# Attention sums carried out in two parts, background projections budgeted by columns, and two state-space steps moved to VectorE

## What was changed

The sums of a query group with more than 8 key blocks (Q of 3 and 2) are copied out and carried in two parts, for blocks 8 and up when block 8 is folded, and for blocks 0 to 7 when block 0 is; there are three `carry` buffers, and the folds of the low part wait for the copy of the high one. The background credit of a phase-0 step is computed from the columns of the step, less those of its folds and of its micro step. The squares of the gated norm (`sq`) and the bf16 copy of the scan's state (`prevb`) are issued by VectorE, at the places of the list where ScalarE had them.

```diff
+ blocks.append(dict(..., n_blocks=nblk,
+                    part=int(nblk > 8 and c < 8), closes=c == 0 or (nblk > 8 and c == 8)))
...
  def folds(seq, n, atleast):
      ready = [T for T in unfolded if T["n"] <= n - (3 if T["i"] >= 0 else 2)]
-     if len(ready) < atleast and not any(T["c"] == 0 for T in ready):
+     if len(ready) < atleast and not any(T["closes"] for T in ready):
          return
...
+ def room(T, folding, m):
+     w = 512 - T["q0"]
+     cols = 3 * w - 60
+     if folding:
+         cols -= 240 + sum(min(280, 532 - X["q0"]) for X in folding)
+     for n, c, g in m:
+         cols -= {"scores": 280, "yoff": 530, "state": 530, "diag": 600, "tr": 1100}.get(n, 0) if not idle(n, c) else 0
+     return cols
...
  if grp and ph == 0:
-     bg_step(S.bg_f, grp[0]["hp"], 2 * (512 - grp[0]["q0"]) + (512 if first else 0))
-     if queue:
-         run_micro(S.micro_f, queue.pop(0))
+     m = queue.pop(0) if queue else []
+     bg_step(S.bg_f, grp[0]["hp"], room(grp[0], S.folds, m) + (512 if first else 0))
+     run_micro(S.micro_f, m)
...
+ def carry_of(T):
+     return 2 * T["part"] if T["n_blocks"] > 8 else 1
...
  # TensorE, cum
- pe.wait_ge(*d_carry[T["u"]].at((T["hp"], T["Q"], 3)))
+ pe.wait_ge(*d_carry[carry_of(T)].at((T["hp"], T["Q"], 3)))
...
  # TensorE, fold_sums
+ if T["part"]:
+     pe.wait_ge(*part_out.at((hp, Q)))
...
- stop=(c == 0), skip_group_check=True)
+ stop=T["closes"], skip_group_check=True)
...
  # ScalarE's list: removed
- e.activation(out=prevbf[:, GS[g]], in_=prev[:, GS[g]], func=AF.Copy).then_inc(*prev_ready.up((c, g)))
...
- e.activation(out=yB[:, GS[g]], in_=yA[:, GS[g]], func=AF.Square, scale=1.0,
-              accum_out=sst[:, g:g + 1]).then_inc(*y_sq.up((c, g)))
...
  # VectorE's list: added, with the same waits
+ e.scalar_tensor_tensor(out=yB[:, GS[g]], in0=yA[:, GS[g]], scalar=1.0, in1=yA[:, GS[g]], op0=ALU.mult,
+                        op1=ALU.mult, accum_out=sst[:, g:g + 1]).then_inc(*y_sq.up((c, g)))
...
+ e.tensor_copy(out=prevbf[:, GS[g]], in_=prev[:, GS[g]]).then_inc(*prev_ready.up((c, g)))
...
  # VectorE, folded
- if T["c"] == 0:
+ if T["closes"]:
...
+     ins = e.tensor_copy(out=carry[k][:], in_=ps[4][:, 0:256])
+     if T["c"]:
+         ins.then_inc(*part_out.up((hp, Q)))
+     else:
+         ins.then_inc(*emptied[4].v.up(("fold", hp, Q)))
...
  # SyncE
+ end = T["n_blocks"] - 1 if c or T["n_blocks"] <= 8 else 8
...
- e.dma_start(out=spt[127:128, T["slot"]:T["slot"] + n - 1, a_, q_:q_ + 256],
-             in_=carry[u][32 * x:32 * x + n - 1, :]).then_inc(*d_carry[u].up((hp, Q, x), 16))
+ e.dma_start(out=spt[127:128, T["slot"]:T["slot"] + end - c, a_, q_:q_ + 256],
+             in_=carry[k][32 * x + c:32 * x + end, :]).then_inc(*d_carry[k].up((hp, Q, x), 16))
```

More of the change, by code:

```diff
@@ L232, in plan_attention @@
                     i = c - 4 * Q
-                    blocks.append(dict(hp=hp, Q=Q, u=u, idx=idx, c=c, i=i, q0=max(i, 0) * 128, slot=base + c, n=nblk))
+                    blocks.append(dict(hp=hp, Q=Q, u=u, idx=idx, c=c, i=i, q0=max(i, 0) * 128, slot=base + c, n_blocks=nblk,
+                                       part=int(nblk > 8 and c < 8), closes=c == 0 or (nblk > 8 and c == 8)))
                 base += nblk
@@ L242, in plan_attention @@
     for n, T in enumerate(tasks):
-        T["blocks"] = T["n"]
         T["n"] = n
@@ L524, in program @@
     spt = sb("spt", [128, NSLOT, 2, 512], BF16)
-    carry = [sb("carry%d" % u, [128, 256], BF16) for u in range(2)]
+    carry = [sb("carry%d" % i, [128, 256], BF16) for i in range(3)]
     wtb = [sb("wtb%d" % i, [128, 2, 512], BF16) for i in range(NWT)]
@@ L586, in program @@
     logits, weighed, masked, valued = sig("logits"), sig("weighed"), sig("masked"), sig("valued")
-    d_fold, d_carry = sig("d_fold"), [sig("d_carry%d" % u) for u in range(2)]
+    d_fold, d_carry, part_out = sig("d_fold"), [sig("d_carry%d" % i) for i in range(3)], sig("part_out")
     og_out = sig("og_out")
@@ L865, in fold_sums @@
                                    rhs=spt[:, T["slot"], a_, lo:hi], start=T["i"] == (1 if half_ == 0 else 3),
-                                   stop=(c == 0), skip_group_check=True)
-            if c == 0:
-                ins.then_inc(*filled[4].up(("fold", hp, Q)))
+                                   stop=T["closes"], skip_group_check=True)
+            if T["closes"]:
+                ins.then_inc(*filled[4].up(("fold", hp, Q, c)))
         unit_at = {(u.kind, u.x, u.g, u.kd): u for u in P.units}
@@ L1089, in ssd @@
             for name, c, g in seq:
[L1090 to L1095, removed]
-                    e.activation(out=prevbf[:, GS[g]], in_=prev[:, GS[g]], func=AF.Copy).then_inc(*prev_ready.up((c, g)))
-                elif name == "expo":
+                if name == "expo":
                     sg = seg[:, g * 8:(g + 1) * 8, :]
@@ L1385, in ssd @@
                         *gated.up((c, g)))
+                elif name == "sq":
+                    dve.wait_ge(*gated.at((c, g)))
+                    if c > 0:
+                        dve.wait_ge(*y_rs.at((c - 1, g, 0)))
+                    e.scalar_tensor_tensor(out=yB[:, GS[g]], in0=yA[:, GS[g]], scalar=1.0, in1=yA[:, GS[g]], op0=ALU.mult,
+                                           op1=ALU.mult, accum_out=sst[:, g:g + 1]).then_inc(*y_sq.up((c, g)))
+                elif name == "prevb":
+                    b = bank_of[("st", c, g)]
+                    dve.wait_ge(*emptied[b].at(("st", c, g)))
+                    if c > 0:
+                        b = bank_of[("yo", c, g)]
+                        dve.wait_ge(*filled[b].at(("yo", c, g)))
+                    e.tensor_copy(out=prevbf[:, GS[g]], in_=prev[:, GS[g]]).then_inc(*prev_ready.up((c, g)))
                 elif name == "norm":
@@ L1412, in folded @@
             for T in seq:
-                if T["c"] == 0:
-                    hp, Q, u = T["hp"], T["Q"], T["u"]
-                    dve.wait_ge(*filled[4].at(("fold", hp, Q)))
+                if T["closes"]:
+                    hp, Q, k = T["hp"], T["Q"], carry_of(T)
+                    dve.wait_ge(*filled[4].at(("fold", hp, Q, T["c"])))
                     if (hp, Q) not in ((0, 3), (0, 0)):
-                        dve.wait_ge(*d_carry[u].at(carry_before(hp, Q) + (3,)))
-                    e.tensor_copy(out=carry[u][:], in_=ps[4][:, 0:256]).then_inc(*emptied[4].v.up(("fold", hp, Q)))
+                        dve.wait_ge(*d_carry[k].at(carry_before(hp, Q) + (3,)))
+                    ins = e.tensor_copy(out=carry[k][:], in_=ps[4][:, 0:256])
[3 more added lines that the diff above has]
+                        ins.then_inc(*emptied[4].v.up(("fold", hp, Q)))
         for S in P.steps:
@@ L1745, in sync @@
             for T in S.folds:
-                if T["c"] == 0:
-                    hp, Q, u, n = T["hp"], T["Q"], T["u"], T["blocks"]
-                    sp.wait_ge(*emptied[4].at(("fold", hp, Q)))
+                if T["closes"]:
+                    hp, Q, c, k = T["hp"], T["Q"], T["c"], carry_of(T)
+                    end = T["n_blocks"] - 1 if c or T["n_blocks"] <= 8 else 8
+                    if c:
+                        sp.wait_ge(*part_out.at((hp, Q)))
+                    else:
+                        sp.wait_ge(*emptied[4].at(("fold", hp, Q)))
                     for x in range(4):
                         a_, q_ = x // 2, 256 * (x % 2)
-                        e.dma_start(out=spt[127:128, T["slot"]:T["slot"] + n - 1, a_, q_:q_ + 256],
-                                    in_=carry[u][32 * x:32 * x + n - 1, :]).then_inc(*d_carry[u].up((hp, Q, x), 16))
+                        e.dma_start(out=spt[127:128, T["slot"]:T["slot"] + end - c, a_, q_:q_ + 256],
+                                    in_=carry[k][32 * x + c:32 * x + end, :]).then_inc(*d_carry[k].up((hp, Q, x), 16))
             for T in S.posts:
```

## The program it belongs to

```python
h = rmsnorm(x, norm_pre)
z_ssd, xbc, dt_raw, q, k, v, z_sb, gates = split(h @ w_in)
# branch A: state-space scan
xs, bm, cm = split(silu(depthwise_conv(xbc)))
y = ssd_scan(xs, dt, a, bm, cm, d_skip)        # chunked, with a carried state
y = gated_group_rmsnorm(y, z_ssd, ssd_norm)    # y*silu(z), mean of squares by group
# branch B: stick-breaking attention, 16 heads of 64
logits = q @ k.T * scale
log_fail = where(mask, log_sigmoid(-logits), 0)
between = reversed_cumsum(log_fail) - log_fail # along the keys
o = where(mask, exp(log_sigmoid(logits) + between), 0) @ v
# merge
merged = g_ssd * (y @ w_ssd_proj) + g_sb * ((o * silu(z_sb)) @ w_sb_proj)
out = x + rmsnorm(merged @ w_out, norm_post)
```

## The kernel as it stood

| | |
|---|---|
| time, median of 3 | 1344.31 us (1343.99 to 1344.89) |
| profiled execution's own time | 1341.72 us |
| its span, slowest core (core 2) | 1340.2 us |
| spans of the 8 cores | 1331.5 to 1340.2 us |
| busy over the span: PE, ACT, DVE | 1217.7, 846.6, 689.4 us |
| attention stage, 240 to 985 us: PE, ACT, DVE busy | 676.20, 615.10, 421.24 us |
| granted PE clock in that stretch | 0.97 of full |
| chain that ended last: PE, ACT, DMA | 68%, 12%, 5% |

### Its profile

How to read it: one execution, slowest core, us unless ns; L and a number is a source line. 1 busy time by engine, 2 the same in 40 slices (tenths; PEclk the granted TensorE clock), 3 DMA queues, 4 the chain that set the end, 5 groups by cost and what they waited for, 6 DMA issues and landing times.

```text
span 1340.2 us, 23675 instructions; the slowest of 8 cores (1331.5 to 1340.2 us)
## 1 busy us (share of the span) xinstructions
PE 1217.7 (91%) x7812; PEld 499.2 (37%) x7812; DVE 689.4 (51%) x1085; ACT 846.6 (63%) x1078; POOL 115.1 (9%) x201
## 2 busy tenths in 40 slices
PE   3899999989899799898999988998989889999997
PEld 1444445322334233234332334332324334444443
DVE  2459874565475375466466556556431232233366
ACT  3637763888788688788887877887875211112232
POOL 2300010000000001000000000000002111200022
PEclk9999999999999899999999999998989999999999
DMA  9746676323031223131311141123009833481643
GB/s 240 147 78 105 101 126 157 50 51 73 34 84 41 49 68 57 46 75 40 64 59 36 48 90 50 34 67 76 31 17 232 130 32 32 41 101 16 190 156 157
DMA packets 134821, 110.04 MB, mean 82 GB/s; under 512 B 85936, under 2 KB 115248, under 8 KB 134704
## 3 DMA queue, kind: packets, MB, share of 16 engines
q1 hardware_dynamic: 69920, 84.04, 20.8%
q0 software_dynamic: 64784, 24.48, 17.1%
HBM read 103.94 MB, written 28.44 MB: 99 GB/s over the span
## 4 chain that ended last, share of the span: by engine, by line
PE 68%; ACT 12%; issue 9%; DMA 5%; DVE 4%; SPq 2%; POOL 1%; ACTq 0%; DVEq 0%; POOLq 0%
PE ps L825 9%; PE ps L959 8%; PE ps L844 7%; PE ps L693 7%; ACT wtb L1126 6%; PE ps L643 6%; PE ps L951 4%; PE ps L974 4%; PE ps L944 4%; PE ps L657 3%; PE ps L689 3%; PE ps L924 3%; PE ps L893 3%; PE ps L864 2%; DMA spt<-carry 2%
## 5 line engine op out<-in xcount | busy, mean ns | idle before, releaser
L1126 ACT ACTIVATE wtb<-ps 128x1024 bf16<-128x1024 f32 (+2 forms) x320 | 272.3, 898 | 87.2 <-PE ps L825 53.4
L1126 ACT ACTIVATE spt<-ps 128x1024 bf16<-128x1024 f32 (+2 forms) x320 | 269.6, 896 | 46.0 <-PE ps L825 44.1
L825 PE MATMUL ps<-qT,kT 64*128 64x512 bf16 (+3 forms) x1280 | 218.2, 357 | 25.1 <-ACT wtb L1126 11.6
L844 PE MATMUL ps<-spt,cb 128*128 128x512 bf16 (+3 forms) x640 | 179.0, 363 | 34.2 <-DMA spt<-carry 23.8
L693 PE MATMUL ps<-hT,wst 128*128 128x512 bf16 x512 | 161.3, 396 | 0.0
L1153 ACT ACTIVATE gs<-ps,bgate 128x512 f32<-128x512 f32 x64 | 43.9, 687 | 183.7 <-PE ps L959 183.7
L825 PEld LDWEIGHTS ps<-qT,kT 64*128 64x128 bf16 x1280 | 62.8, 93 | 207.4 <-issue 201.3
L1476 DVE TENSOR_TENSOR tt<-ps,gs 128x512 f32<-128x512 f32 x64 | 44.2, 691 | 175.4 <-ACT gs L1153 175.4
L959 PE MATMUL ps<-hT,wst 128*128 128x512 bf16 x512 | 116.8, 382 | 0.0
L893 PE MATMUL ps<-wtb,vtok 128*64 128x512 bf16 (+3 forms) x640 | 90.6, 361 | 0.9 <-ACT wtb L1126 0.5
L844 PEld LDWEIGHTS ps<-spt,cb 128*128 128x128 bf16 x640 | 40.3, 99 | 136.1 <-issue 130.3
(11 more groups left out here) (146 smaller groups left out, 1470.0 us busy)
## 6 DMA issues: line engine op xcount, KB each, us to landing
seg<-cs_rows SPq DMA_DIRECT2D x32, 512.0 KB, 4.0
wst<-w_in POOLq DMA_DIRECT2D x32, 256.0 KB, 6.4
wst<-w_in POOLq DMA_DIRECT2D x5, 1024.0 KB, 13.7
region<-x SPq DMA_DIRECT2D x8, 512.0 KB, 13.4
xmore<-x SPq DMA_DIRECT2D x8, 512.0 KB, 14.1
sz_rows<-zst SPq DMA_DIRECT2D x32, 128.0 KB, 5.0
xs_rows<-xst SPq DMA_DIRECT2D x16, 256.0 KB, 3.2
xsc<-xs_rows SPq DMA_DIRECT2D x16, 256.0 KB, 3.0
```

What stands on the lines that cost most here:

```text
L825: ins = e.matmul(ps[b0 + a_][:, q0:512], lhsT=kT[par][pr, c * 128:(c + 1) * 128], rhs=qT[par][pr, Q * 512 + q0:(Q + 1) * 512], start=opens ...
L844: ins = e.matmul(ps[b0 + a_][:, q0:512], lhsT=CB(CI_NEGGE), rhs=sap[:, a_, :], start=opens, stop=not opens, skip_group_check=True)
L1126: e.activation(out=dst, in_=psall[:, b0:b0 + 2, q0:512], func=fn).then_inc(*weighed.up(n))
```

## A guess before measuring

The prediction took TensorE's busy time, 676.2 us of the 745 us attention stage, as the floor, with only 69 us of idleness to win. Its terms gave 1344 - 20 - 5 - 3 = 1316 us, range 1300 to 1332 us.

## On the chip

The kernel now needs 3.7% less time.

The kernel takes 1293.93 us (median of 4 runs, 1292.77 to 1295.08) against 1344.15 us (4 runs) before: a ratio of 0.9628, 95% interval 0.9611 to 0.9644, so 50 us faster.

What follows compares the result with a forecast made beforehand.

Steps and rivals of the forecast that it cites:

- The place of the wait: Running-sum matmuls waiting for the carried sums' transfer, before a sixteen-block group's second pass: about 20 of 23.8 us to go.
- What the wait is worth: In the attention stage, only TensorE's idle time can be won; of the 23.8 us wait about 20 us.
- None of it should hold TensorE: Price of carrying in two parts: another 0.42 us copy and four small transfers per long group, without holding TensorE.
- Little of the 44 us returns: 5 us: ScalarE loses squares, accumulator reads and state copies, 44 us; TensorE's short waits for it total 20 to 30 us; 5 us return.
- The evener credit: Background projections move from blocks with folds to blocks without; their total stays, and evener steps may return about 3 us.
- The feared slower way: Smaller background budgets force projections in bursts while masks queue behind VectorE's work, ending near 1350 us; chance of slower 0.08.
- both larger terms: The 20 us from the wait for the carried sums and the 5 us from work taken off ScalarE.

## Review

### Why the prediction was right in direction and too small

The main cause of the 50 us is that TensorE no longer stands at the start of the second pass of each sixteen-block group waiting for the sums carried through memory transfers: with the carrying in two parts alone the kernel took 1316.0 us, a ratio of 0.9812, 25 us or half of the gain, and the second passes of these groups shrank from 236.1 to 203.6 us in sum. (The second pass of a group has the running sums, exp and the product with v; the first has logits, softplus and folds.) The move of squares and state copies to VectorE alone gave 12.5 us, and the background credit by columns alone 7 us. The three add up to 44.5 us, and about 5 us more come when they are together, which is hardly clear of noise. By the times of the passes, most of it is that the credit alone made the second passes of the sixteen-block groups 6.3 us longer, but only 2.4 us longer with the two parts in place.

- **The place of the wait: right.** The prediction took the 23.8 us wait of the running sums as the largest piece and expected 20 us of it to go; 23.5 us went (0.3 us are left).
- **What the wait is worth: mis-sized.** The term was its idle time and nothing else, since the prediction took TensorE's busy time, 676.2 us, as a floor. It was none: with the two parts alone the second passes of the sixteen-block groups gained 32.5 us, and of that only some 19 us were idle time; TensorE's busy time, summed over these passes, fell from 202.9 to 189.5 us, for the same matmuls. (Over the whole change it fell from 706.2 to 684.2 us in the stage; all four are medians of the six cores whose traces have every matmul.) This fits the clock: with TensorE idle the granted clock fell to 0.50, and it stayed there after the work resumed. The time at half clock in the stage fell from 44 to 10 us with the two parts alone. That the lost clock comes from the idleness was shown by filling the waits with matmuls by zero: nothing was taken out, half-clock time fell to 17 us, and the kernel became 8 us faster (ratio 0.994).
- **"None of it should hold TensorE": wrong.** The prediction said so of the added copy and transfers. But the folds of the low part wait for the copy of the high part, 7.0 us in eight times, 0.75 to 1.17 us each. It is in the first pass of the groups with 12 blocks; with the two parts alone, where the wait is 7.5 us, these passes grew from 173.2 to 182.1 us. There block 8 is a diagonal block, which the fold list holds back one step longer than block 7, so both come ready in the same batch: the fold of 8, the copy and the fold of 7 run straight after one another. So the carrying in two parts returned 25 us net and not the 32 us of the second passes.
- **"Little of the 44 us returns: 5 us": the step that failed most in proportion.** That was for the 44 us of work taken off ScalarE, which was taken for slack because TensorE's waits for it were short. They were short, but many, and all of the moved work lies in second passes, where TensorE waits for ScalarE's exp: with the two steps moved alone, TensorE's waits for exp went from 20.5 to 11.8 us, and the kernel gained 12.5 us, all in second passes (8.0 us in the rounds with the sixteen-block group, 4.5 us in the others) and none in first ones. The 9 us of waits explain most of it. The remaining 4 us go with 5 us less time at half clock (39.3 against 44.4 us); that the one causes the other was not tried. The prediction had set 5 us against waits that it had itself put at 20 to 30 us. The 44 us, on the other hand, were too many: the records of these instructions overlap their neighbours by 0.1 us and more, and ScalarE's busy time fell by 30 us (846.6 to 816.6 us) when the steps were moved alone.
- **The evener credit: 3 us forecast, 7 us measured** (4 to 9 by the interval). First passes became 5 to 6 us shorter in each kind of group, and the second passes of the long groups 6 us longer where the carried sums still came late; with the sums in two parts they grew by only 2 us. Why they grow is not shown.
- **The feared slower way did not appear.** It was that projections would be forced ahead in bursts while masks queue behind VectorE's new work. VectorE took on 37 us (22.0 + 2.7 + 12.7), but TensorE's folds waited for masks 8.7 us against 10.1 us before, and TensorE's waits for projected q, k and v come to 1.7 us against 0.9 us. The copy of the state takes 0.42 us there, not the 0.68 us that the prediction took from a two-operand row. The Trainium skill, "VectorE: DVE Perf Modes", section "The perf-mode tier table (the rule you actually need)", gives a copy of fp32 a faster mode than a two-operand operation on fp32; the 422 ns of the copy against the 681 ns of the two-operand multiplication of the same size agree.

The predicted 28 us were thus 20 + 5 + 3, against 25 + 12.5 + 7 and some 5 together. That the chance of 0.86 for faster came true owes to the right place of the wait; the time fell below the range of 1300 to 1332 us because both larger terms were too small.

### What to carry to other kernels

In this kernel a wait of TensorE cost its length plus what the work behind it lost at half clock; read the granted clock in the windows after the wait and not only the mean over the run, and do not take a busy time that holds such stretches for a floor. A wait for a result that comes in one piece can go when the parts needed first are sent first, but look whether what was one dependency at the end becomes a new one in the middle. Work taken off an engine that is not the bottleneck can pay even though the waits for it are each under 1 us: sum them, and look in which pass the work and the waits lie.

### What was not expected of the hardware

In the slowest core before, TensorE waited nine times for the carried sums, 0.8 to 6.2 us each, most of them 2 to 3 us; every one of these waits has a stretch at half clock that begins during it or at most 1.1 us after its end. These nine stretches make up 41 of the 51 us at half clock in the stage. Matmuls by an all-zero matrix, placed in the wait, kept the clock up at all turns of the sixteen-block group but that of the longest wait, in the slowest core of that run. The transfers of the carried sums are small (four of 7.5 KB for the longest group), but SyncE issues them one after another, 0.754 us each by the median, so that the running sums went on 4.8 us after the first issue began (536.13 to 540.92 us). At 434.65 us, when loads of projection weights began a microsecond later and the DMA share rose to about 1, it was 8.8 us; that these loads were the cause was not tried.
